# Moving weight conversions and the first expert loads out of the Pool queue before the expert stage of a hybrid transformer layer

## The diff under test

Experts 0 to 4 of the order of work are now all converted ahead and loaded by SP, behind the last stores of token rows; experts 0 and 1 were loaded directly by Pool. The eight conversions of the first gate loop stand where seven stood; the second gate has five, all up to unit 21, where six stood up to unit 30 and one more after the loop. Nineteen experts are converted instead of twenty, and the set is another one: from expert 10 on, 13 experts are loaded directly in the expert stage, where 10 were.

```diff
-NPC = 20
+NPC = 19
...
-        PRE = [s for s in range(2, NE) if s not in (11, 13, 15, 17, 19, 21, 23, 25, 27, 30)]
+        PRE = list(range(10)) + [11, 13, 15, 18, 20, 22, 25, 27, 29]
...
-            if i in (1, 5, 8, 12, 15, 19, 22):
+            if i in (1, 4, 7, 10, 13, 16, 19, 22):
                 precast(1)
...
-            if i in (12, 16, 20, 24, 27, 30):
+            if i in (9, 12, 15, 18, 21):
                 precast(1)
         for g in rt[:-1]:
             for _ in g:
...
                 MS(xg[i][h], 0.0, "pool")
-        wload(0)
-        wload(1)
-        precast(1)
         wo_mm(12)
...
-        for p_ in range(2, 5):
+        for p_ in range(0, 5):
             wload(p_)
```

## The computation

```python
h = modulate(rmsnorm(x, norm1_g), sh1, sc1)            # x: (8, 2048, 1024)
x = x + g1 * token_mixer_latent(h, ...)                # short conv + windowed attention, two sigmoid gates, w_o
h = modulate(rmsnorm(x, norm2_g), sh2, sc2)
# hierarchical MoE: top-1 group of 4, top-2 of its 8 experts, 32 experts of width 256
for e in range(32):
    a, u = split(h @ w_up[e], 2)
    y = y + combine[:, e:e+1] * ((silu(a) * u) @ w_down[e])
out = rmsnorm(x + g2 * y, final_g)
```

## The kernel as it stood

| what | value |
|---|---|
| time, median of 3 (lowest to highest) | 1096.2 us (1093.3 to 1105.26) |
| profiled execution, own time / span of the slowest core | 1102.43 us / 1100.9 us |
| spans of the eight cores | 1067.4 to 1100.9 us |
| busy share of the span: PE, DVE, ACT, POOL | 65%, 49%, 36%, 30% |
| DMA queue of Pool (q0) | 103.82 MB, 65.2% of 16 engines' span |
| DMA queue of the other engines (q1) | 85.26 MB, 25.2% of 16 engines' span |
| large issues of the whole run, us to landing (median) | conversions x20, 46.9; loads from w_cast x20, 34.3; direct loads x12, 32.7 |

### Profiler output for the unedited kernel

How to read it: one execution, slowest core, us unless ns; L and a number is a source line. 1 busy time by engine, 2 the same in 40 slices (tenths; PEclk the granted TensorE clock), 3 DMA queues, 4 the chain that set the end, 5 groups by cost and what they waited for, 6 DMA issues and landing times. The chain is left out here.

```text
span 1100.9 us, 15933 instructions; the slowest of 8 cores (1067.4 to 1100.9 us)
## 1 busy us (share of the span) xinstructions
PE 713.9 (65%) x4967; PEld 424.0 (39%) x5048; DVE 543.3 (49%) x1047; ACT 399.5 (36%) x719; POOL 332.4 (30%) x309
## 2 busy tenths in 40 slices
PE   0149999989889897997972005347776556776400
PEld 0146444445445443443431004235554434555300
DVE  0165866548778785344545302224553345454443
ACT  0483233236456531857763002112222112222162
POOL 2020000034345420000334205065544465655300
PEclk9969999999899998999986557768888788889855
DMA  9999999999999649995599996989877899999688
GB/s 136 318 221 160 114 141 135 135 132 126 112 108 130 73 96 219 172 216 198 93 163 174 156 182 190 250 158 184 164 159 164 192 193 203 197 202 229 104 255 359
DMA packets 70715, 190.25 MB, mean 173 GB/s; under 512 B 15192, under 2 KB 15576, under 8 KB 65760
## 3 DMA queue, kind: packets, MB, share of 16 engines
q0 software_dynamic: 38256, 103.82, 65.2%
q1 hardware_dynamic: 32096, 85.26, 25.2%
q10 hardware_dynamic: 272, 0.07, 0.0%
HBM read 238.74 MB, written 88.64 MB: 297 GB/s over the span
## 5 line engine op out<-in xcount | busy, mean ns | idle before, releaser
L326 PE MATMUL ps<-s_B 128*128 128x512 bf16 (+3 forms) x3664 | 624.7, 331 | 43.2 <-DVE s_B L288 14.9
L326 PEld LDWEIGHTS ps<-s_B 128*128 128x128 bf16 (+1 forms) x3744 | 341.0, 100 | 313.0 <-issue 102.9
L319 ACT ACTIVATE s_B<-ps 128x512 bf16<-128x512 f32 (+4 forms) x350 | 182.7, 576 | 324.1 <-PE ps L326 294.8
L334 PE MATMUL ps<-s_identb,s_B 128*128 128x128 bf16 x816 | 73.5, 261 | 219.2 <-DMA s_B<-h_rows,s_slst 169.0
L334 PEld LDWEIGHTS ps<-s_identb,s_B 128*128 128x128 bf16 x816 | 65.2, 119 | 229.2 <-issue 226.8
L319 ACT ACTIVATE s_B<-ps,s_B,s_A 128x256 bf16<-128x256 bf16 (+1 forms) x156 | 78.6, 584 | 194.5 <-PE ps L334 190.6
L297 DVE SCALAR_TENSOR_TENSOR s_B<-ps,s_slst,s_B 128x512 f32<-128x512 f32 x128 | 88.0, 744 | 120.2 <-DMA acc_rows<-s_B,s_slst 105.5
L288 DVE TENSOR_TENSOR s_B<-ps,s_B 128x512 f32<-128x512 f32 (+2 forms) x156 | 101.6, 670 | 82.7 <-PE ps L326 62.3
L1069 POOL DMA_INDIRECT acc_rows<-s_B,s_slst x64 | 102.5, 1602 | 116.1 <-DVE s_B L297 88.5
L294 DVE TENSOR_SCALAR s_B<-ps,s_A,s_B 128x256 bf16<-128x256 bf16 (+1 forms) x156 | 55.4, 417 | 95.3 <-PE ps L334 93.9
L1054 POOL DMA_INDIRECT s_B<-h_rows,s_slst x64 | 67.0, 1048 | 91.8 <-DMA s_slst<-slot_list 45.8
(11 more groups left out here) (75 smaller groups left out, 241.9 us busy)
## 6 DMA issues: line engine op xcount, KB each, us to landing
w_cast<-wmoe POOLq DMA_DIRECT2D x20, 1536.0 KB, 46.9
s_B<-w_cast SPq DMA_DIRECT2D x20, 1536.0 KB, 34.3
s_B<-wmoe POOLq DMA_DIRECT2D x12, 1536.0 KB, 32.7
s_B<-x SPq DMA_DIRECT2D x32, 512.0 KB, 20.7
s_B<-wada POOLq DMA_DIRECT2D x12, 1024.0 KB, 31.2
s_B<-win POOLq DMA_DIRECT2D x8, 1024.0 KB, 31.7
acc_rows<-s_B SPq DMA_DIRECT2D x16, 512.0 KB, 16.5
s_B<-acc_rows SPq DMA_DIRECT2D x16, 512.0 KB, 12.6
```

The source lines that it names most:

```text
L319: S.op("act", lambda e: e.activation(out=out, in_=a, func=func, **kw), aps(a, scale, bias), aps(out, accum))
L326: ins = e.matmul(o, lhsT=l, rhs=r, start=s0, stop=s1)
L334: ins = e.transpose(o, i_, identb[:])
```

## Expected

The prediction took list writes waiting behind large transfers in Pool's DMA queue to hold up the experts, whose stage has its DMA queues 88% full. Minus 32, minus 3, plus 15 gave about minus 20: 1076 us, range 1058 to 1094.

## Measured

Faster: a run takes 1.5% less time than it did.

Over 20 runs each the kernel takes 1081.03 us (median; 1074.64 to 1092.65) where the kernel before takes 1096.4 us: a ratio of 0.9854, 95% interval 0.983 to 0.9877, or about 16 us less. In a few executions the cores of one die run at a lower granted clock and the time is longer; every ratio here leaves these out, a median may hold some. In the profiled execution the eight cores span 1060.1 to 1083.7 us, 1070.2 in the mean; before it was 1067.4 to 1100.9 and 1083.3.

What follows compares the result with a forecast made beforehand.

Steps and rivals of the forecast that it cites:

- The list of slots, with which the experts' rows are gathered, is read 31 to 34 us earlier after its last write: Between second gate and experts: without three large transfers ahead, the last list write lands 5 to 8 us after issue, not 39.
- The second gate ends some 3 us earlier through less traffic: Before the experts: with less traffic the last norm and router tiles may end some 3 us earlier.
- The expert stage gives back 12 to 18 us: Expert stage: three more experts loaded directly through Pool's queue cost 12 to 18 us, entered in the sum as plus 15.
- engine time: Expert stage: a direct load takes 9 us instead of 5, so 12 us more DMA time in queues already 88% full.
- gathers that stand behind the loads: Expert stage: gathers wait behind direct loads in Pool's queue, about 6 us each, 18 us for three more.

## Looking back

### Why the prediction was right, and where its terms were off

The forecast was 1076 us within 1058 to 1094; measured were 1081 us, 15 to 16 us less than before where 20 were forecast. The main cause is the one named: two direct loads and a conversion no longer stand in Pool's DMA queue ahead of the last list writes. With only these three taken out of the kernel before, the first experts began at 636.1 us instead of 664.5 (means of eight cores), the same as after the whole change (636.4), and the kernel took 0.9804 of the time, 21 us less. Part of the 28 us may be the chip: on the chip of that run an unchanged front half began the first experts at 659.8 us, so there it was 23.7. About half of what the change saves there is lost again to three more direct loads in the expert stage.

- **The list of slots, with which the experts' rows are gathered, is read 31 to 34 us earlier after its last write: right in kind, 24 to 30 in size.** From the start of the last write to the read of the list it was 37.3 us before and 7.0 after, so 30.3 us less; on another chip the front half of the kernel before took 31.1 us, and with the three transfers out 7.4, so 23.7 less. That the writes waited for the transfers in their own queue shows twice. On the slowest core before the change, the conversion issued at 581.6 us landed 69.3 us later, at 651, and the list was read at 655.6. And in the kernel with only the three out SP's five loads ran in the other queue at the same time and kept the engines 92 to 96% busy, and the list still came 7.4 us after its last write. The Trainium skill, "DMA: Bandwidth & Descriptors", section "Two DMAs through the same engine are not ordered", says that within one queue of an engine descriptors start in order; the trace agrees, with 37.3 against 7.4 us.
- **The second gate ends some 3 us earlier through less traffic: wrong, it ended 5.2 us later.** No row stood behind this term. The last list write starts at 620.2 us instead of 615.0. The conversions were not gone but moved ahead: five instead of three at 399 us, still under way when the gate stores its rows (on the slowest core Pool's queue had 66% of the engines between 500 and 520 us, on the same core before the change 0). Between 500 and 540 us a row store took 27.4 us to land after the change, in the median of the slowest core,

```profile
h_rows<-s_B SPq DMA_DIRECT2D x4, 256.0 KB, 27.4
```

  and on the same core before it took 4.1:

```profile
h_rows<-s_B SPq DMA_DIRECT2D x3, 256.0 KB, 4.1
```

  Only four row buffers are there, so ScalarE came to wait for a store, 1.6 to 14.2 us on seven of eight cores, 4.3 in the mean of all; before the change no core waited more than 0.2 us. On the slowest core after the change, 480 to 545 us:

```profile
ACT s_B L319 <- DMA h_rows<-s_B: 5.7, 1, 5.7
```

  In the kernel before with only the three transfers out, where the conversions stay at their places, the last write starts at 614.9 us. So moving the conversions makes the gate end later; that the waits for stores are all of it is not shown, as one core that waited for none was 5.4 us later too.
- **Left out of the sum: the way from the list to the first transposes,** 12.2 us before and 9.2 after, 3.0 less. With the three transfers out but the other conversions kept it is 13.8 us. Neither there nor after the change does a conversion still run in this stretch, but SP's loads do: in it SP's queue moved 1.8 to 3.4 MB on the eight cores with the conversions kept, 0 to 1.1 after the change. So moving the conversions costs 5 us ahead of the list and saves about as much behind it; whether the loads were further on because the conversions were out of their way or because the list came 5 us later, no run tells apart. Together: minus 30.3, plus 5.2, minus 3.0, which is minus 28.1 us at the first experts, where minus 35 were forecast. That the sum came as near as it did is in part luck: the term for the second gate missed by 8 us, and one that was not in the sum made up 3 of them.
- **The expert stage gives back 12 to 18 us: right, 15.0 in the mean** (first transposes to the end, 418.8 to 433.8 us, one execution each). That the direct loads do it is shown both ways: the kernel after with ten direct loads took 0.9768 of the time instead of 0.9854, about 9 us less, and the kernel before with thirteen took 1.012, about 13 us more. Their price in engine time is as forecast: up to the final read of `acc_rows` Pool's queue takes 27.7 us more of the engines for 4.7 MB (means of eight cores), 5.9 us per MB, and SP's 13.8 us less, 2.9 us per MB. The DMA work of the stage grows by 13.9 us (323.4 to 337.3), its length by 14.0.
- **By what way: the forecast left two open, engine time and gathers that stand behind the loads; at least about half is engine time, the rest is open.** PE's waits for gathers grew by only 2.4 us in the mean (90.9 to 93.3, without the first); DVE's waits for the scatters grew by 15 (112 to 127), but a third output buffer took all of these away and the time stayed within its noise (0.9837 against 0.9854, where 0.972 was expected if they were the cause). And three transfers in SP's queue, which stand ahead of no scatter or gather, cost 8.8 us of the mean span. They took 16.9 us of engine time, though, and the three direct loads 13.9; at the same rate the direct loads would cost some 7 us by engine time (an estimate from these runs), of the 13 that they cost. The Trainium skill, "DMA: Bandwidth & Descriptors", section "Issuing engines are not separate DMA queues", says that transfers run on the same 16 engines whichever engine starts them; the trace agrees: with the added SP transfers Pool's queue moved 41.8 instead of 42.5 MB in 360 us (means of eight cores). Whether the rest, some 6 us, comes from the direct loads' place in Pool's queue is open: timed by the slowest core, the intervals with and without the SP transfers overlap.

### What to carry to other kernels

Before a stage that starts with a few small transfers, look at what stands ahead of them in the same DMA queue: taking three large transfers out of it brought the next stage 24 to 28 us forward and the time down by 21, and how early the rest had been issued did not matter to the list as long as the queue had worked it off. Where two queues share engines that are 88% busy, price a transfer first by its engine time per MB in its queue, in whichever queue it stands; here the sum told the stage's length only to within some 9 us. The longest wait in the list of waits need not be what bounds, as removing it showed. And work moved ahead is not work saved: ask which stores or loads it now runs beside.

### What the runs showed of the hardware

- Within the expert stage a load from Pool's queue that converts from fp32 to bf16 cost 5.9 us of the engines per MB in SBUF, a plain load from SP's queue 2.9. Plain transfers added to SP's queue cost 3.6 (16.9 us for 4.7 MB), so the price was not the same in each kernel.
- The expert stage ran at a DMA share of 0.875 to 0.897 in all eight kernels (work over length, means of eight cores), with waits of quite different kinds. Between these two shares the same work differs by some 9 us in length.
- With conversions in the other queue a row store of 256 KB took 27.4 us to land, without them 4.1 (500 to 540 us, medians of one core, after and before the change). Between 560 and 640 us, where the kernel before has transfers in Pool's queue and the kernel after has none, it is the other way round: 16.8 before, 3.0 after (the slowest core of each).
- Small writes waited for large transfers ahead of them in their own queue, not for those in the other: the last list write was followed by the read of the list after 37.3 us behind two loads and a conversion, after 7.4 us beside five loads in SP's queue that kept the engines 92 to 96% busy.
